# The last head's inverse read back through a second DMA queue

## The chip, the cores and the metric

One Trainium2 chip, all 8 of its cores. Every core runs the same program on its own 64 positions of the sequence and on all the positions before them; the cores do not talk to each other. The metric is the device time of the slowest core in microseconds (us), as the median over runs.

## The reference

An encoder of two layers over 512 positions of 1024 features, in float32. Layer 0 mixes positions by a gated DeltaNet, layer 1 by sliding-window attention. The part that the change touches, cut to its core:

```python
# layer 0: per head (8 heads) and per chunk of 64 positions
lower = where(strict, (k * beta) @ k.T * decay, 0)
a_mat = lower + eye(CHUNK)
u, w = triangular_solve(a_mat, [v * beta, k * beta * exp(g)])
for n in chunks:                               # the recurrence over the chunks of a head
    v_new = u[n] - w[n] @ state
    o = q_dec[n] @ state + attn[n] @ v_new
    state = state * exp(g_last[n]) + k_dec[n].T @ v_new
# each layer: mixer, then MLP, then a gated per-layer embedding
h = h + square(relu(rmsnorm(h) @ w_up)) @ w_down
h = h + (p @ w_proj) * sigmoid(rmsnorm(h) @ w_gate)
```

## The kernel before

**Weights.** All matrices stand in HBM as 104 pieces of 1 MB (128 partitions of 8 KB). SyncE (`load_piece`, L174 to L194) loads them in a fixed order, each as two DMAs of 512 KB (128 rows of 4 KB), into a ring of places in SBUF: 8 places in the DeltaNet stage, 18 from the MLP of layer 0 on. Before each piece SyncE waits until the piece that had the place has been used (`tile_done`, counted by TensorE). All DMAs of the kernel are issued by SyncE, so all stand in one queue, in program order.

**DeltaNet as a pipeline over heads.** Step i (0 to 9) works on four heads at once (`steps`): `a` = i gets its decay, Gram matrix and lower triangle; `c` = i - 1 gets its inverse finished; `b` = i - 2 runs the recurrence over its four tiles of 128 positions; `p` = i + 1 gets its keys. The order of the work on each engine is written out by hand: `dn_step_pe`, `dn_step_act`, `dn_step_dve`, `dn_step_pool`. The projections of later heads (and in steps 8 and 9 the products with the output matrix) are cut into units that `fill(place)` puts between the steps of the recurrence on TensorE.

**The inverse of a head** goes by way of HBM. VectorE makes the lower triangle (`low`), SyncE writes it to HBM and reads its 16x16 diagonal blocks back, one block a partition (`lower_sp`). VectorE inverts the blocks (`pairs_inverse`, then `blocks_inverse(2)`, `(4)`, `(8)`, then `blocks_out`, which tells `blk_ok`). SyncE (`blocks_sp`) writes the inverted blocks to HBM (2 DMAs, `blk_out`), waits until they have landed, and reads them back as 64x64 tiles: two DMAs of 64 KB for the inverse (`blk_in[0]`) and two for its transpose (`blk_in[1]`), each of 64 partitions x 4 tiles x 256 bytes. One step later TensorE's `lower(0)` (L1078) waits for `blk_in[0]` and `corner(0)` (L1101) for `blk_in[1]`; both stand in the middle of TensorE's list for the step, so all that stands behind waits too. Between the two stand a solve of the recurrence and, in step 8, one unit of the embedding's projection (`pp_unit`).

**Around the last head** (a = 7) SyncE's list is: lower triangle, three pieces, `p`, the blocks' write, the wait, the four read-backs, and then 12 more pieces and `x_own`, which already belong to the next stages. ScalarE's list in step 8 begins with the tanh of v (L895), the scaling of head 5's output (L1520), the tanh of q (L899) and of z (L905), and two copies of `pp` (L830); the tanh of q waits for GpSimd's convolution (L871).

**The MLP of layer 0** runs over 8 groups of 512 hidden features. ScalarE's list for a group (`copies_act`) is: rounded copies of the next group's up-weights (`up_hi_act`), of this group's second down-weights (`down_hi_act`, L1699, which waits until TensorE has used the copy before), the square of the transposed hidden values into `Y` (L1977, `y_in`), and a rounded copy of half of it (`y_hi_act`). TensorE's products with the first down-weights wait for `y_in`; those with the second (`down_parts_pe`) for the remainders that VectorE (`down_lo_dve`, `y_lo_dve`) and GpSimd (`down_lo_pool`) make of these copies.

Of the kernel before, what the change touches and what calls it, by code (L numbers as in the profile page):

```python
# [30 lines left out]
HEADS_A = 8  # L31
# [10 lines left out]
GROUPS = FF // S  # L42
# [26 lines left out]
K_, V_, Q_, Z_ = range(4)  # L69
# [57 lines left out]
def hybrid_trunk(nc, x, x_own, p_own, pos_own, prev_bias, panels, gate_w, cols_a, conv_cols, dn_a_log, dn_dt_bias,  # L127
                 kv_bias, q_bias, out_bias, sink_cols, norm_final, out):
    ctx = ExitStack()
    with ctx:  # L130
# [231 lines left out]
        blk_out = [sem(f"blk_out{w}") for w in range(2)]  # L362
        blk_in = [sem(f"blk_in{w}") for w in range(2)]
# [330 lines left out]
        def half_tiles(w, h):  # L694
            d = invD.ap()[w].rearrange("(t h j) r -> t h (j r)", t=NT, h=2)[:, h, 0:CH * CH]
            return d.rearrange("t (p c) -> p t c", c=CH)
# [4 lines left out]
        def diagonal(d, width=P):  # L701
            return d[:, :, 0:B16 * width].rearrange("w b (r c) -> b w r c", c=width)[:, :, :, 0:B16]
# [9 lines left out]
        def blocks_sp(sp, a):  # L712

            sp.wait_ge(blk_ok, a + 1)
            for w in range(2):
                if a:

                    sp.wait_ge(blk_in[w], 32 * a)
                sp.dma_start(diagonal(invD.ap(), CH)[:, w], blk[0:NB, w, 0:B16 * B16].rearrange("b (r c) -> b r c", c=B16)).then_inc(blk_out[w], 16)
            for w, dst in enumerate((inv[a % 2], invT[a % 2])):  # L720
                sp.wait_ge(blk_out[w], 16 * a + 16)
                for h, r in enumerate(blockOf):
                    sp.dma_start(dst[r], half_tiles(w, h)).then_inc(blk_in[w], 16)

        def dn_sp(sp):
            sp.wait_ge(blank_ok, 1)
# [174 lines left out]
        def tanh_z_act(act, h):  # L901
            src = projected(act, Z_, h)
            if h:
                act.wait_ge(zf_ok, h)
            nc.scalar.activation(tanhZ, src[:, 0:P], ACT.Tanh, scale=0.5).then_inc(tanh_z, 1)  # L905
# [271 lines left out]
        def dn_step_act(act, b, c, a, p):  # L1177

            c_ = nc.scalar

            def q_part():
                if b is None:
                    return
                act.wait_ge(r_ok, 3 * b + LAST_T)
                if b:
                    act.wait_ge(otr_done, b)
                c_.activation(oTok[:], bank[BW][:, P:2 * P], ACT.Copy, scale=gate[:, b, EG_, LAST_T:NT]).then_inc(oq_ok, 1)

            def squares_of_out():
                if b is None:  # L1190
                    return
                act.wait_ge(o_ok, b + 1)
                c_.activation(yF[:], oTok[:], ACT.Square, accum_out=os4[:, 0:1]).then_inc(osq_ok, 1)

            def inverse(l):
                if c is None:
                    return
                act.wait_ge(xtr_done, NG * c + l + 1)
                if l < NG - 1:
                    c_.copy(invT[c % 2], compact[BZ]).then_inc(xtr_ok, 1)  # L1200
                else:
                    r0, r1 = blockOf
                    c_.copy(solT[c % 2][r1, :, r1], compact[BZ][r1])
                    c_.copy(solT[c % 2][r0, :, r0], compact[BZ][r0]).then_inc(xtr_ok, 1)

            if a is not None:
                act.wait_ge(dec_done, a + 1)
                c_.activation(decT, t4(bank[BY]), ACT.Exp).then_inc(dec_ok, 1)
            if c == 0:
                tanh_z_act(act, c)  # L1210
                tanh_v_act(act, c)
                tanh_q_act(act, c)
            elif c is not None:
                tanh_v_act(act, c)
                if b:
                    normed_out_act(act, b - 1)
                tanh_q_act(act, c)
                tanh_z_act(act, c)
            elif b:
                normed_out_act(act, b - 1)  # L1220
            if c == HEADS_A - 1:
                pp_act(act, 0)
                pp_act(act, 1)
            if a == 0:

                tanh_k_act(act, p)
                split_hi_act(act, a + 2, K_)
                taps_v_act(act, a)
                squares_k_act(act, p)
                decayed_keys_act(act, p)  # L1230
                taps_q_act(act, a)
                split_hi_act(act, a + 1, V_)
                return
            if a is not None and a + 2 < HEADS_A:
                split_hi_act(act, a + 2, K_)
            if a == 1:
                taps_k_act(act, p)
                taps_v_act(act, a)
                inverse(0)
            else:  # L1240
                inverse(0)
                if p is not None:
                    taps_k_act(act, p)
            inverse(1)
            q_part()
            if p is not None:
                tanh_k_act(act, p)
                split_hi_act(act, a + 1, V_)
            if a is not None and a != 1:
                taps_v_act(act, a)  # L1250
            squares_of_out()
            if p is not None:
                squares_k_act(act, p)
            if a == HEADS_A - 1:
                taps_q_act(act, a)
            if c is not None:
                squares_q_act(act, c)
            if p is not None:
                decayed_keys_act(act, p)
            if a is not None and a != HEADS_A - 1:  # L1260
                taps_q_act(act, a)

        def dn_step_dve(dve, b, c, a, p):
# [72 lines left out]
            def pairs_inverse():  # L1336
                if a is None:
                    return
                dve.wait_ge(low_in, 16 * a + 16)
                v.tensor_copy(xt[:, 1:B16 * B16:2 * B16 + 2], lb[:, 1:B16 * B16:2 * B16 + 2])  # L1340
                dve.drain()
# [63 lines left out]
            solved(1)  # L1405
            if a is not None and a + 2 < HEADS_A:
                split_lo_dve(dve, a + 2, K_)
            if a == HEADS_A - 1:
                pairs_inverse()
                blocks_inverse(2)  # L1410
            advance(1)
            residual(2)
            if a == HEADS_A - 1:

                grown(0)
                silu_v_dve(dve, c)
                masked(1)
                blocks_inverse(4, sides=(0,))
                solved(2)
                blocks_inverse(4, sides=(1,))  # L1420
                advance(2)
                grown(1)
                blocks_inverse(8, sides=(0,), ends=(0,))
                residual(3)
                blocks_inverse(8, sides=(0,), ends=(1,))
                masked(2)
                blocks_inverse(8, sides=(1,), ends=(0,))
                solved(3)
                grown(2)
                blocks_inverse(8, sides=(1,), ends=(1,))  # L1430
                blocks_out()
                advance(3)
            else:
                grown(0)
                if c:
                    silu_v_dve(dve, c)
                masked(1)
                solved(2)
                pairs_inverse()
                blocks_inverse(2)  # L1440
                advance(2)
                grown(1)
                blocks_inverse(4, sides=(0,))
                residual(3)
                blocks_inverse(4, sides=(1,))
                masked(2)
                if a == 0:
                    gate_z_dve(dve, a)
                solved(3)
                if a and p is not None:  # L1450
                    silu_k_dve(dve, p)
                if a == 0:
                    split_lo_dve(dve, a + 1, V_)
                blocks_inverse(8, sides=(0,))
                grown(2)
                advance(3)
                blocks_inverse(8, sides=(1,))
                blocks_out()
                scaled_values()
                if a and p is not None:  # L1460
                    split_lo_dve(dve, a + 1, V_)
            if a == HEADS_A - 1:
# [502 lines left out]
        def copies_act(act, i, u):  # L1965

            for g in range(GROUPS):
                if u == U_HALVES:
                    hid_free(act, i, g)
                    nc.scalar.copy(hid[:, g % 2, :], bank[UP[g % 2]]).then_inc(hid_ok, 1)  # L1970
                else:
                    if g + 1 < GROUPS:
                        up_hi_act(act, g + 1, 0)
                        up_hi_act(act, g + 1, 1)
                    down_hi_act(act, g)
                    y_free(act, i, g)
                    nc.scalar.activation(Y[:, g % 2].rearrange("p k t -> p (k t)"), bank[HT[g % 2]], ACT.Square).then_inc(y_in, 1)  # L1977
                    y_hi_act(act, g)


# [470 lines left out]
```

## Time and profile before

| | |
|---|---|
| median of 3 runs (all) | 554.67 us (554.02, 554.67, 555.43) |
| profiled execution, its time and its span | 553.53 us; span 551.8 us (slowest core, core 4) |
| TensorE busy | 489.5 us (89%) |
| VectorE, ScalarE, GpSimd busy | 282.0, 215.0, 220.2 us |
| DMA | 119.27 MB, mean 216 GB/s, all but instruction loads in one queue (q1) |

The profile is of one execution. Its own time is 1.7 us above its span. Times below count from the first instruction of core 4. The DeltaNet stage ends near 297 us, layer 0 near 418 us, attention near 461 us. An entry such as `[3.78 <-DVE state L1289]` behind an instruction is the idle time of its engine just before it, and what ended that. PEclk is the granted clock of TensorE as a share of full speed: 1.00 is 2.4 GHz, 0.50 is 1.2 GHz.

### The profile page before, as it was taken

How to read it: one execution, taken by the hardware profiler on the slowest of the kernel's cores; microseconds unless marked ns; L12 is line 12 of the kernel's file. 1: busy time of each engine (PE TensorE's matmuls, PEld its weight loads, DVE VectorE, ACT ScalarE, POOL GpSimd, SP SyncE). 2: the span in 40 equal slices, each digit the busy share in tenths (PEclk: the TensorE clock that was granted, in tenths of full speed). 3: DMA queues.
4: the chain of work that ended last, by engine and by line, in shares of the span. 5: the costliest groups of instructions: out<-in, count | busy, mean ns of one | idle time of the engine just before them, and what ended most of it. 6: DMA issues, size and time to landing. Idle time of an engine off the chain costs nothing.

```text
span 551.8 us, 8416 instructions; the slowest of 8 cores (540.7 to 551.8 us)
## 1 busy us (share of the span) xinstructions
PE 489.5 (89%) x2984; PEld 323.7 (59%) x2984; DVE 282.0 (51%) x606; ACT 215.0 (39%) x501; POOL 220.2 (40%) x276
## 2 busy tenths in 40 slices
PE   0899778999999999969899999999898958999982
PEld 0656657787878787847565677776543323444430
DVE  0745747686868685836444955655214252101134
ACT  4648415172727272704114655563212042100022
POOL 3446466475757574723112866766202000000000
PEclk9999888999999999979999999999999978999998
DMA  6960443505050505071899999999989999999920
GB/s 175 275 195 21 155 120 97 174 18 186 18 184 13 188 15 185 6 233 62 224 321 325 341 339 329 341 318 325 352 268 294 343 394 351 323 314 346 351 107 19
DMA packets 58457, 119.27 MB, mean 216 GB/s; under 512 B 26096, under 2 KB 30576, under 8 KB 58416
## 3 DMA queue, kind: packets, MB, share of 16 engines
q1 hardware_dynamic: 58416, 118.73, 66.8%
q8 instruction: 24, 0.39, 0.3%
q14 instruction: 17, 0.14, 0.1%
HBM read 115.57 MB, written 3.15 MB: 215 GB/s over the span
## 4 chain that ended last, share of the span: by engine, by line
PE 38%; issue 36%; POOLq 6%; POOL 6%; DVE 5%; DMA 5%; ACT 2%; DVEq 2%; ACTq 0%; SPq 0%
PE psum L202 9%; PE psum L232 6%; PE psum L233 6%; PE psum L234 6%; PE psum L1119 2%; POOL tapsV L871 2%; POOLq L874 2%; PE psum L1078 2%; PE psum L1101 2%; PE psum L1004 2%; PE psum L1013 1%; DMA lowBlk<-low_blocks 1%; DVEq L1363 1%; PE psum L989 1%; POOLq L1509 1%
## 5 line engine op out<-in xcount | busy, mean ns | idle before, releaser
L1790 POOL TENSOR_TENSOR rs<-ms,small 128x1 f32<-128x1 f32 (+1 forms) x6 | 3.3, 546 | 145.8 <-DVE ms L1783 145.8
L232 PE MATMUL psum<-aH,wH 128*128 128x512 f32 x104 | 48.1, 462 | 3.2 <-DVE lowRaw L223 3.2
L871 POOL TENSOR_TENSOR tapsK<-tapsK 128x511 f32<-128x511 f32 (+2 forms) x24 | 30.6, 1291 | 40.8 <-ACT tapsK L844 39.6
L202 PE MATMUL psum<-wRawMore,X 128*64 128x512 f32 (+1 forms) x136 | 46.0, 597 | 0.0
L871 POOL TENSOR_TENSOR tapsV<-tapsV 128x511 f32<-128x511 f32 (+2 forms) x24 | 34.4, 1445 | 28.4 <-ACT tapsV L844 27.2
L233 PE MATMUL psum<-aH,lowRaw 128*128 128x512 f32 x104 | 42.4, 407 | 0.0
L234 PE MATMUL psum<-aL,wH 128*128 128x512 f32 x104 | 42.1, 405 | 0.0
L202 PE MATMUL psum<-wRaw,X 128*64 128x512 f32 (+1 forms) x120 | 36.7, 628 | 0.0
L202 PE MATMUL psum<-aQ,wRaw 128*128 128x132 f32 (+1 forms) x256 | 34.7, 280 | 0.4 <-ACT tapsV L844 0.4
L202 PE MATMUL psum<-wRawMore,Y 128*64 128x512 f32 (+1 forms) x120 | 34.8, 594 | 0.0
L202 PEld LDWEIGHTS psum<-aQ,wRaw 128*128 128x128 f32 x256 | 31.4, 192 | 1.7 <-issue 1.0
L1952 DVE TENSOR_SCALAR hidT<-psum 128x256 f32<-128x256 f32 x8 | 3.4, 424 | 52.8 <-PE psum L1886 52.8
L202 PEld LDWEIGHTS psum<-wRawMore,X 128*64 128x64 f32 (+1 forms) x136 | 16.0, 152 | 21.2 <-issue 20.3
L202 PE MATMUL psum<-wRaw,Y 128*64 128x512 f32 (+1 forms) x72 | 23.9, 596 | 2.6 <-ACT Y L1977 2.6
L1691 POOL TENSOR_TENSOR lowRawMore<-wRawMore,wHi 128x512 fp32r<-128x512 f32 x9 | 23.5, 2616 | 5.4 <-ACT wHi L1680 5.4
L844 ACT ACTIVATE tapsV<-psum,convCols 128x512 f32<-128x512 f32 (+3 forms) x32 | 19.3, 686 | 15.4 <-PE psum L234 15.0
L1970 ACT COPY hid<-psum 128x512 f32<-128x512 f32 x8 | 4.7, 585 | 52.8 <-PE psum L202 52.8
L232 PEld LDWEIGHTS psum<-aH,wH 128*128 128x128 f32 x104 | 20.8, 200 | 6.1 <-issue 3.6
L202 PEld LDWEIGHTS psum<-wRaw,X 128*64 128x64 f32 (+1 forms) x120 | 12.8, 153 | 19.2 <-issue 18.4
L202 PEld LDWEIGHTS psum<-wRawMore,Y 128*64 128x64 f32 (+1 forms) x120 | 13.8, 150 | 16.8 <-issue 15.3
L234 PEld LDWEIGHTS psum<-aL,wH 128*128 128x128 f32 x104 | 20.4, 196 | 4.8
L228 POOL TENSOR_TENSOR lowRaw<-wRaw,wH 128x512 fp32r<-128x512 f32 x13 | 17.3, 1330 | 14.2 <-ACT wH L218 13.9
(318 smaller groups left out, 1172.1 us busy)
## 6 DMA issues: line engine op xcount, KB each, us to landing
wRaw<-in_panels SPq DMA_DIRECT2D x114, 512.0 KB, 11.6
wRawMore<-in_panels SPq DMA_DIRECT2D x94, 512.0 KB, 15.6
low_blocks<-work SPq DMA_DIRECT2D x8, 256.0 KB, 2.4
work<-in_x SPq DMA_DIRECT2D x3, 512.0 KB, 6.7
xScaled<-inv_blocks SPq DMA_DIRECT2D x16, 64.0 KB, 3.8
inv<-inv_blocks SPq DMA_DIRECT2D x16, 64.0 KB, 3.1
gdw<-in_x SPq DMA_DIRECT2D x1, 512.0 KB, 8.8
inv_blocks<-blk SPq DMA_DIRECT2D x16, 32.0 KB, 1.9
```

What stands on the lines that cost most here:

```text
L202: return nc.tensor.matmul(o, x, w, start=first, stop=last)
L228: nc.gpsimd.tensor_tensor(part_source(j, D // 2, D, low_raw), part_source(j, D // 2, D), wH[:, j % NS, D // 2:].bitcast(F32), ALU.subtract ...
L232: nc.tensor.matmul(o, wh, xh, start=first, stop=False)
L233: nc.tensor.matmul(o, wl, xh, start=False, stop=False)
L234: return nc.tensor.matmul(o, wh, xl, start=False, stop=last)
L844: last = nc.scalar.activation(tapsOf[kind][:, c, c:S], src[:, 0:S - c], ACT.Copy, scale=w)
L871: return g.tensor_tensor(buf[:, o, c], buf[:, o, c], buf[:, i, c], ALU.add)
L874: pool.drain()
L1004: nc.tensor.matmul(bank[BO][:, 0:P], solT[b % 2][:, n, :], rhs, start=True, stop=True).then_inc(xr_done, 1)
L1078: per_block(lambda t, r: nc.tensor.matmul(compact[BY][r, t], lowT[c % 2][r, t, r], inv[c % 2][r, t], start=True, stop=True)).then_inc(t_do ...
L1101: per_block(lambda t, r: nc.tensor.matmul(compact[BX][r, t], inverse_tr(l, r, t), tMask[r, t], start=True, stop=True)).then_inc(p_done, 1)
L1691: nc.gpsimd.tensor_tensor(low_raw(n)[:, LO:], raw(n)[:, LO:], wHi[:, half, LO:].bitcast(F32), ALU.subtract).then_inc(part_lo2, 1)
```

## The change

For the last head (a = 7) the four read-backs are no longer issued by SyncE: the loop is now a function `blocks_in(engine, a)`, which ScalarE calls in step 8 behind its tanh of z and ahead of its two copies of `pp`. ScalarE issues on a DMA queue of its own. SyncE goes on with the next weight pieces as soon as it has issued the blocks' write. For the other heads nothing of this changes. Four orders are changed too: on VectorE in step 7 the first two levels of the blocks' inverse move behind the update of the state, the residual and the first growth of head 6's inverse; in step 0 the remainder of head 1's value weights moves ahead of the 4x4 level; in step 1 the scaled values of head 0 move ahead of the last half of the 8x8 level; and on ScalarE, for the last group of layer 0's MLP, the square comes ahead of the copies of the down-weights.

```diff
@@ blocks_sp (SyncE), and a new function
                 sp.dma_start(diagonal(invD.ap(), CH)[:, w], blk[...]).then_inc(blk_out[w], 16)
+
+            if a != HEADS_A - 1:
+                blocks_in(sp, a)
+
+        def blocks_in(engine, a):
             for w, dst in enumerate((inv[a % 2], invT[a % 2])):
-                sp.wait_ge(blk_out[w], 16 * a + 16)
+                engine.wait_ge(blk_out[w], 16 * a + 16)
                 for h, r in enumerate(blockOf):
-                    sp.dma_start(dst[r], half_tiles(w, h)).then_inc(blk_in[w], 16)
+                    engine.dma_start(dst[r], half_tiles(w, h)).then_inc(blk_in[w], 16)
@@ dn_step_act (ScalarE)
                 tanh_q_act(act, c)
                 tanh_z_act(act, c)
+                if c == HEADS_A - 1:
+                    blocks_in(act, c)
@@ dn_step_dve (VectorE), a == 7
-            if a == HEADS_A - 1:
-                pairs_inverse()
-                blocks_inverse(2)
             advance(1)
             residual(2)
             if a == HEADS_A - 1:
                 grown(0)
+                pairs_inverse()
+                blocks_inverse(2)
                 silu_v_dve(dve, c)
@@ dn_step_dve, a < 7
                 blocks_inverse(2)
+                if a == 0:
+                    split_lo_dve(dve, a + 1, V_)
                 advance(2)
...
-                if a == 0:
-                    split_lo_dve(dve, a + 1, V_)
                 blocks_inverse(8, sides=(0,))
                 grown(2)
                 advance(3)
+                if a == 1:
+                    scaled_values()
                 blocks_inverse(8, sides=(1,))
                 blocks_out()
-                scaled_values()
+                if a != 1:
+                    scaled_values()
@@ copies_act (ScalarE), MLP of layer 0
-                    down_hi_act(act, g)
+                    if g + 1 < GROUPS:
+                        down_hi_act(act, g)
                     y_free(act, i, g)
                     nc.scalar.activation(Y[...], bank[HT[g % 2]], ACT.Square).then_inc(y_in, 1)
+                    if g + 1 == GROUPS:
+                        down_hi_act(act, g)
                     y_hi_act(act, g)
```

## Rows read from the trace of the kernel before

**Rows 1.** Busy time by stretch: us, engines' busy us, clock, DMA share, GB/s.
```profile
500.00:520.00 20.00, 20.00 (x99) 8.80 (x96) 1.70 (x4) 1.17 (x2) 0.00 (x0) 1.00 1.00 332
```
**Rows 2.** Waits of TensorE, 400 to 552 us: total, times, longest.
```profile
PE psum L1737 <- DVE h L1838: 5.1, 5, 1.4
```
**Rows 3.** The last weight DMAs (line L194, issues between 500 and 520 us).
```profile
L194 SPq DMA_DIRECT2D wRawMore<-in_panels x7: 483/1059/3302, 498.6 to 514.4; - x7
...
DMA to landing us min/median/max: 15.3/17.7/20.5
```
**Rows 4.** Timeline of TensorE, the last weight piece: start, duration, instruction.
```profile
539.48 1.94 PE L202 MATMUL psum<-wRawMore,X 128*64 128x512 f32 x8
```
**Rows 5.** Chain of waits around the last head's read-back: start, duration, what.
```profile
257.42 3.51 DMA inv_blocks<-blk
...
261.57 3.20 DMA inv<-inv_blocks
...
264.81 0.68 PE psum L1078 x16
...
268.49 0.61 PE psum L1101 x16
```
**Rows 6.** Timeline of VectorE in step 7.
```profile
241.71 0.16 DVE L1340 COPY blk<-lowBlk 32x8 f32<-32x8 f32 x1 [3.71 <-DMA lowBlk<-low_blocks]
...
247.82 0.42 DVE L1301 TENSOR_TENSOR xScaled<-psum,maskLev 128x256 f32<-128x256 f32 x1 [1.91 <-PE psum L1078]
```
**Rows 7.** Timeline of TensorE in steps 7 and 8.
```profile
238.85 0.49 PE L1013 MATMUL psum<-vNew,kDec 128*128 128x128 f32 x2
...
243.80 0.79 PE L989 MATMUL psum<-state,qk 128*128 128x128 f32 x2 [3.78 <-DVE state L1289]
...
263.28 0.49 PE L989 MATMUL psum<-state,work 128*128 128x128 f32 x2 [0.54 <-DVE state L1287]
```
**Rows 8.** Timeline of VectorE in steps 1 and 2.
```profile
91.60 0.67 DVE L1327 TENSOR_TENSOR vSc<-psum,kScale 128x512 f32<-128x512 f32 x1
...
94.93 0.34 DVE L1279 TENSOR_SCALAR vNew<-psum,cK 128x128 f32<-128x128 f32 x1
```
**Rows 9.** Timeline of TensorE in steps 1 and 2.
```profile
75.68 1.12 PE L1078 MATMUL psum<-xScaled,work 64*64 64x64 f32 x16 [3.71 <-DMA xScaled<-inv_blocks]
...
92.42 0.77 PE L1004 MATMUL psum<-vSc,xScaled 128*128 128x128 f32 x2 [2.01 <-DVE vSc L1327]
...
96.61 0.38 PE L1013 MATMUL psum<-vNew,kDec 128*128 128x128 f32 x2
```
**Rows 10.** Timeline of ScalarE and GpSimd at the start of step 8.
```profile
263.35 0.26 ACT L905 ACTIVATE tanhZQ<-psum 128x128 f32<-128x128 f32 x1
...
261.64 1.46 POOL L871 TENSOR_TENSOR tapsQ<-tapsQ 128x128 f32<-128x128 f32 x3
```
**Rows 11.** Read-back DMAs of the last head (line L723).
```profile
DMA to landing us min/median/max: 3.1/3.3/3.5
```
**Rows 12.** Timeline of SyncE behind the last read-back.
```profile
263.55 1.07 SPq L194 DMA_DIRECT2D wRaw<-in_panels  x2
...
264.67 7.64 SPq L194 DMA_DIRECT2D wRawMore<-in_panels  x10
```
**Rows 13.** Busy time by stretch, columns as in rows 1: behind an idle TensorE.
```profile
244.00:247.00 3.00, 3.00 (x27) 2.25 (x29) 1.28 (x3) 0.03 (x1) 0.00 (x0) 0.50 1.04 419
```
**Rows 14.** Timeline at the end of layer 0's MLP, all engines.
```profile
391.50 1.99 ACT L1699 CAST wHiDown<-wRaw 128x1024 fp32r<-128x1024 f32 x2 [8.36 <-PE psum L234]
393.39 0.59 ACT L1977 ACTIVATE Y<-psum 128x512 f32<-128x512 f32 x1
...
394.03 3.70 PE L202 MATMUL psum<-wRaw,Y 128*128 128x512 f32 x8 [2.63 <-ACT Y L1977]
...
395.19 1.49 DVE L1721 TENSOR_TENSOR YL<-Y,YH 128x256 fp32r<-128x256 f32 x1
...
397.17 0.80 PE L232 MATMUL psum<-wHiDown,YH 128*128 128x512 f32 x1
```

## The prediction

> **What bounds the kernel now.** I read the stretches of time first, then the waits of TensorE and the weights' last DMAs, then the chain of waits through the last head, and last the timelines around each edit. The second half looks bound by DMA: between 500 and 520 us the DMA engines are busy all the time at 332 GB/s [rows 1]. It is not. In the list of TensorE's waits from 400 us on no row names a DMA of weights, and the longest in total is 5.1 us for a residual on VectorE [rows 2]. The last weight DMAs are issued at 514.4 us and land 15.3 to 20.5 us behind their issue, so by 534.9 us at the latest [rows 3]; TensorE begins the last piece at 539.48 us [rows 4]. The ring simply keeps DMA full ahead of TensorE. So weights that come earlier buy nothing in this trace, and the chain of instructions through TensorE sets the end: what happens to TensorE's list in the DeltaNet stage comes out at the end one for one.
>
> In that chain the last head's inverse stands with its round trip through HBM [rows 5]: the blocks' write is issued at 257.42 and has landed 3.51 us later; the read-back that ends the wait is issued at 261.57 and lands 3.20 us later, at 264.77; `lower(0)` starts at 264.81 and `corner(0)` at 268.49, 3.68 us behind it. The other two read-backs have landed by then and delay nothing.
>
> **Order in step 7: a gain of 3.8 us up to the read-back.** VectorE stood 3.71 us before the first copy of the pairs, waiting for the diagonal blocks to come back from HBM [rows 6]. Behind that copy stood the update of the state, whose input TensorE had ready when the product at 238.85 ended; TensorE therefore stood idle 3.78 us, until 243.80 [rows 7]. Now state, residual and growth run inside VectorE's wait; the pairs still start at 241.71, and three instructions fewer stand between them and the blocks' end. The later wait of 1.91 us for TensorE [rows 6] goes too. I take 3.8 us, TensorE's gap, for everything in steps 7 and 8 that hangs on it: below 3.3 only if VectorE's list is the next bound, above 4.4 only if also the slow clock behind the gap counts (below). Next late is VectorE itself with the 4x4 and 8x8 levels.
>
> **Orders in steps 0 and 1: a gain of 1.3 us.** In step 1 TensorE waited 2.01 us for the scaled values, made at 91.60 [rows 8, 9]. They now come before the last products of the 8x8 level, and the wait goes. What is late next is VectorE's `vNew`: its list before it is as long as before, so it still ends at 94.93 + 0.34 = 95.27, and the product that needs it moves from 96.61 to about 95.3 [rows 8, 9]: 1.3 us. The price is that head 1's blocks end 0.67 us later, one instruction [rows 8]; its read-back then has less cover. Bounds: 2.0 (the whole wait) and 0. In step 0 TensorE gets head 1's value weights earlier, but it then stands before the first head's read-back, at 75.68, after an idle 3.71 us [rows 9]: the gain is lost there, 0.
>
> **The read-back on ScalarE.** Here two things are lost. First, ScalarE reaches it late: its tanh of z ends at 263.35 + 0.26 = 263.61, behind the convolution on GpSimd that ends at 261.64 + 1.46 = 263.10 [rows 10], while SyncE began at 257.42 + 3.51 = 260.93. All of this moves 5.1 us (3.8 + 1.3) ahead, so ScalarE issues at 258.5; the blocks' write, issued at 252.3, has landed by 255.8, so this semaphore costs nothing. Behind the waiting ScalarE stand only the two copies of `pp`, which nothing ahead of `lower(0)` needs. Undisturbed, the pair would land as before 264.77 - 260.93 = 3.84 us behind the start: at 262.3.
>
> Second, it is not undisturbed. In the kernel before, a read-back took 3.1 to 3.5 us [rows 11], and the engines held nothing else then: the first weight DMA behind it was issued at 263.55 [rows 12]. Now SyncE issues weights from about 253 on, at the pace of the ten that took 7.64 us [rows 12], or 0.76 us each, while 332 GB/s moves one (512 KB) in 1.6 us. At 258.5 some seven are issued and about three have moved: every DMA engine has weights waiting, and will until far behind the read-back. [...] A read-back DMA is 64 x 4 rows of 256 bytes, 16 for each of the 16 engines; a weight row of 4096 bytes takes an engine 4096 x 16 / 332 GB/s = 0.20 us [rows 1]; so each read-back DMA takes 16 x 0.20 = 3.15 us. The first pair lands at 258.5 + 3.3 [rows 11] + 2 x 3.15 = 268.1, the second at 274.4. `lower(0)` is then at 268.1, and `corner(0)`, which could follow 3.68 us later, waits for the second pair: 274.4 where it was 268.49, 5.9 us later. Everything behind it in steps 8 and 9 is the same list, and moves with it.
>
> [...]
>
> **The clock.** Behind the idle 3.78 us of step 7 the granted clock was 0.50, the level of 1.2 GHz, from 244 to 247 us [rows 13], with TensorE busy all that time: 1.5 us of its work lost. That idle time goes. In its place TensorE will stand before `lower(0)`, from 263.28 + 0.49 - 5.1 = 258.7 [rows 7] on: nearly as long even undisturbed. In my case the slow stretch lies inside the wait for the second pair and costs nothing; in the others it costs 1.5 us.
>
> **End of layer 0's MLP: a gain of 0.4 us.** TensorE stood 2.63 us, to 394.03, for the square, which stood behind ScalarE's copies of 391.50 (1.99 us) [rows 14]. Its input was there before the copies, so the square leaves the path. But the products with the second half, which began at 397.17, need VectorE's remainder, which ends at 395.19 + 1.49 = 396.68 and stands behind the same copies: they begin at 396.7. Of 2.63 us, 0.4 to 0.5 is left; below 0 only if the copies start later, and they do not.
>
> **Sum.** For the profiled execution, 553.53 us (span 551.8 and 1.7 around it): + 5.9 - 0.4 = 559.0. The median of the runs shown is 1.14 us above this execution, so I forecast 554.67 + 5.5 = 560.2 us. A shift of 0.3% (1.7 us) is about what a measurement of this kernel can tell from no change.
>
> **Rivals.** (1) The engines alternate by whole DMAs: a turn costs one weight DMA, 1.6 us. The first pair lands at 258.5 + 3.3 + 2 x 1.6 = 265.0, the second at 268.2; `corner(0)` comes 3.68 us behind `lower(0)` and 1.5 us for the clock, at 270.2. That is 1.7 later, less 0.4: 556.0 us. For it: a DMA's rows stand together in its queue. Against it: the small packets that the profile shows. [...]
>
> (2) On the other side: the second queue's rows pass at once, since 16 rows of 256 bytes are little beside a weight row. The pair lands at 262.3, 2.5 us earlier than before; less 0.4; the clock takes back up to 1.5. That is 551.8 to 553.3, say 552.5 us. It decides from a second pair landed before 266 us on the old axis, which leaves `corner(0)` no wait. [...] Against it: rows 1 and 12, the backlog.
>
> (3) The weights bind after all, and the head start of some 10 us (from 263.55 to about 253) comes out at the end: 544 us. Against it: rows 2 to 4.
>
> **Chances.** Forecast 0.47; rival 1 0.24 (of which 0.07 over 0.3%); rival 2 0.27 (of which 0.09 within 0.3%); rival 3 0.02. So slower 0.54, same 0.26, faster 0.20. The forecast's own range is 557 to 563: turns cost less if an engine at times has no weights ready, more if the slow clock comes back behind the second wait. The range over the cases, 552.0 to 562.5, leaves out the fast end of rival 2, rival 3 and the forecast's top.
>
> **What the profile after would show.** Step 7: no idle 3.78 us on TensorE, the blocks' write about 5 us earlier. Read-back: ScalarE's four issues behind the tanh of z near 258.5; landing over 9 us for the first pair and over 15 us for the second would bear out alternation by rows, 6 us rival 1, under 4 us rival 2. The wait of TensorE before L1101 should be named by the transposed read-back. MLP: L1977 right behind the transposes, and a wait of under 2 us before L232. I would be wrong if TensorE waits for weights anywhere, or if `corner(0)` is not later than 268.5 us.

## The result, and the profile after

The changed kernel takes 566.47 us (median of 4 runs, 564.07 to 577.72) beside 555.05 us for the kernel before (4 runs, 554.02 to 558.03). The ratio is 1.0212, with a 95% interval of 1.0158 to 1.0265: slower by 11.8 us (2.12% of 555; by the interval 8.8 to 14.7). The forecast was 560.2 us with a range up to 562.5. So the direction was right, the size half of what came, and the time lies outside the range. Ratios here leave out executions in which cores of one half of the chip ran at a lower clock, and so does the table below for (e) of e10; medians of all runs include them, so for the experiments I give ratios.

The profiled execution took 567.47 us, its span 565.7 us on core 4, the same core as before (551.8 us): 13.9 us more. I begin where the chain of waits of before had the round trip [rows 5]. The timelines of SyncE and ScalarE after (start, duration, engine, line, operation; `SPq` and `ACTq` issue DMAs):

```profile
254.81 1.89 SPq L719 DMA_DIRECT2D inv_blocks<-blk  x2
256.74 0.97 SPq L194 DMA_DIRECT2D wRaw<-in_panels  x2
257.75 8.33 SPq L194 DMA_DIRECT2D wRawMore<-in_panels  x10
...
259.14 0.31 ACT L904 ACTIVATE tanhZQ<-tapsQ 128x128 f32<-128x128 f32 x1 [1.01 <-POOL tapsQ L876]
259.23 0.63 ACTq L728 DMA_DIRECT2D inv<-inv_blocks  x1
259.36 0.26 ACT L910 ACTIVATE tanhZQ<-psum 128x128 f32<-128x128 f32 x1
259.89 2.93 ACTq L728 DMA_DIRECT2D inv<-inv_blocks  x3
```

The blocks' write is issued 2.6 us earlier than before, the weights go on at 256.74, and ScalarE issues the first read-back at 259.23. The read-back's longest landing time, from the view of its line, was 3.5 us before [rows 11]; now it is

```profile
DMA to landing us min/median/max: 2.4/2.7/19.6
```

(minimum and median are those of the other heads, which SyncE still issues). TensorE's timeline shows what that does to `lower(0)` and `corner(0)`, which stood at 264.81 and 268.49 [rows 5]:

```profile
273.83 1.12 PE L1083 MATMUL psum<-inv,work 64*64 64x64 f32 x16 [13.28 <-DMA inv<-inv_blocks]
...
281.41 0.68 PE L1106 MATMUL psum<-xScaled,inv 64*64 64x64 f32 x16 [2.38 <-DMA inv<-inv_blocks]
```

`corner(0)` is 12.9 us late by the chain of rows 5, and 13.0 by the timeline of before, in which it starts at

```profile
268.42 0.68 PE L1101 MATMUL psum<-xScaled,inv 64*64 64x64 f32 x16
```

The waits of TensorE from 414 us on name no weights, and their first row repeats rows 2 to the tenth:

```profile
PE psum L1746 <- DVE h L1847: 5.1, 5, 1.4
```

So what is late at `corner(0)` is late at the end, and the head start of the weights (256.74 in place of 263.55 [rows 12]) buys nothing. The remaining 0.9 us of the 13.9 come at the end of layer 0's MLP. The square goes ahead of the copies, and TensorE no longer waits for it; but the second half of the products comes behind a wait for the remainder, and then runs slowly (timeline, and busy time by stretch with the columns of rows 1):

```profile
408.17 1.48 DVE L1730 TENSOR_TENSOR YL<-Y,YH 128x256 fp32r<-128x256 f32 x1
...
409.75 0.47 PE L232 MATMUL psum<-wHiDown,YH 128*128 128x512 f32 x1 [1.94 <-DVE YL L1730]
```
```profile
410.30:413.30 3.00, 3.00 (x8) 2.30 (x7) 0.75 (x1) 0.00 (x0) 0.00 (x0) 0.50 1.02 259
```

On the axis of before, 13.0 us earlier, L232 begins at 396.75, 0.42 us ahead of rows 14. Then the granted clock is 0.50 for 3 us.

**One core is not enough.** All cores run one program, but their stages do not take the same time. The table is read from the timelines of all 8 cores of the profiled execution of each kernel: means in us of (a) the last lower triangle's write to the blocks' write, (b) blocks' write to first read-back issue, (c) blocks' write to `lower(0)`, (d) blocks' write to `corner(0)`, (e) `corner(0)` to the end.

| kernel | a | b | c | d | e | ratio to before (95%) |
|---|---|---|---|---|---|---|
| before | 20.2 | 2.5 | 6.6 | 10.5 | 284.5 | 1 |
| changed | 18.2 | 5.5 | 18.4 | 26.6 | 285.7 | 1.0212 (1.0158, 1.0265) |
| e1 read-back only | 19.9 | 5.8 | 18.7 | 26.9 | 285.6 | 1.0328 (1.0271, 1.0384) |
| e2 orders only | 17.7 | 2.4 | 6.5 | 10.1 | 284.0 | 0.9903 (0.9866, 0.9940) |
| e3 weights held | 17.9 | 5.8 | 9.7 | 15.3 | 285.1 | 1.0014 (0.9973, 1.0056) |
| e4 rows of 128 B | 17.3 | 5.8 | 26.9 | 33.0 | 284.4 | 1.0307 (1.0265, 1.0350) |
| e5 rows of 1 KB | 17.8 | 5.6 | 14.8 | 20.8 | 284.9 | 1.0112 (1.0032, 1.0193) |
| e6, e12 step 7 only | 17.3 | 2.3, 2.6 | 6.3, 6.5 | 10.0, 10.5 | 284.0, 286.0 | 0.9895, 0.9959 (below) |
| e7 MLP order only | 20.3 | 2.0 | 6.3 | 10.2 | 284.1 | 1.0016 (0.9981, 1.0051) |
| e8 DeltaNet orders | 17.4 | 2.1 | 6.3 | 10.2 | 284.7 | 0.9934 (0.9900, 0.9968) |
| e9 held, issued early | 17.2 | 2.8 | 8.1 | 13.7 | 286.2 | 0.9971 (0.9914, 1.0028) |
| e10 two pieces | 17.3 | 5.8 | 12.4 | 18.3 | – | 1.0032 (0.9990, 1.0075) |
| e11 without step 0 | 17.5 | 2.8 | 6.7 | 10.5 | 286.3 | 0.9920 (0.9882, 0.9957) |

### The profile page after: what moved, and what is told of

Its sections match the earlier page's. It is cut to its first block, busy times and chain, and to the rows that moved or that the text cites. A ratio compares the mean times of both kernels' runs of the same rounds, so it can differ in the third digit from the quotient of the medians.

```text
span 565.7 us, 8416 instructions; the slowest of 8 cores (557.4 to 565.7 us)
## 1 busy us (share of the span) xinstructions
PE 491.5 (87%) x2984; PEld 324.7 (57%) x2984; DVE 281.3 (50%) x606; ACT 215.0 (38%) x501; POOL 220.4 (39%) x276
## 3 DMA queue, kind: packets, MB, share of 16 engines
q10 hardware_dynamic: 1088, 0.26, 0.2%
HBM read 115.57 MB, written 3.15 MB: 210 GB/s over the span
## 4 chain that ended last, share of the span: by engine, by line
issue 38%; PE 33%; POOLq 7%; POOL 7%; DMA 6%; DVE 4%; ACT 2%; DVEq 1%; ACTq 1%; SPq 0%
PE psum L202 8%; PE psum L232 5%; PE psum L234 5%; PE psum L233 5%; DMA inv<-inv_blocks 3%; POOLq L879 2%; POOL tapsV L876 2%; PE psum L1124 2%; PE psum L1106 1%; PE psum L1018 1%; PE psum L1083 1%; PE psum L1009 1%; POOLq L1518 1%; POOL lowRaw L228 1%; PE psum L994 1%
## 5 line engine op out<-in xcount | busy, mean ns | idle before, releaser
L232 PE MATMUL psum<-aH,wH 128*128 128x512 f32 x104 | 47.7, 459 | 3.5 <-DVE zF L933 3.5
L202 PEld LDWEIGHTS psum<-wRawMore,X 128*64 128x64 f32 (+1 forms) x136 | 16.0, 152 | 21.1 <-issue 20.3
L232 PEld LDWEIGHTS psum<-aH,wH 128*128 128x128 f32 x104 | 20.5, 197 | 6.4 <-issue 3.9
L202 PEld LDWEIGHTS psum<-wRaw,X 128*64 128x64 f32 (+1 forms) x120 | 12.8, 153 | 19.3 <-issue 18.5
L202 PEld LDWEIGHTS psum<-wRawMore,Y 128*64 128x64 f32 (+1 forms) x120 | 13.8, 150 | 16.8 <-issue 15.3
L232 PE MATMUL psum<-wHi,XH 128*128 128x512 f32 x56 | 22.7, 404 | 0.0
## 6 DMA issues: line engine op xcount, KB each, us to landing
wRaw<-in_panels SPq DMA_DIRECT2D x114, 512.0 KB, 11.2
```

What stands on the lines that cost most here:

```text
L202: return nc.tensor.matmul(o, x, w, start=first, stop=last)
L232: nc.tensor.matmul(o, wh, xh, start=first, stop=False)
```

## The experiments

The theory: the orders gain, and the read-back loses more, because on each DMA engine its rows alternate with the rows of the weights that SyncE no longer holds back. The rivals: ScalarE's lateness, a second queue that is slow by itself, harm from the orders, or a price by bytes or by whole DMAs.

**e1, the read-back alone.** Only `blocks_in(act, c)` of the change, on the orders of before.

```diff
                 tanh_z_act(act, c)
+                if c == HEADS_A - 1:
+                    blocks_in(act, c)
```

> The kernel before with the read-back of the last head alone on ScalarE, all orders as before. Contention theory (the rows of the read-back alternate with the weights' rows on each DMA engine): ScalarE issues at about 263.6 us, SyncE goes on with weights at about 259, the ten weight DMAs and x_own that fit into the ring stand ahead or beside, so the four read-backs land 10 to 20 us after issue and corner(0) starts at 281 to 286 instead of 268.5: +12.5 to +17 us, 567.5 to 572 us. Rival (what costs is only that ScalarE reaches the read-back later): ScalarE issues 2.7 us later than SyncE did, landing 3.5 us after issue: +2.7 us, 557.7 us.

Measured: +3.28%, 18.2 us, just above the range of the contention theory. (d) grows by 16.4 us. ScalarE's lateness is 3.3 of them (b).

**e2, the orders alone.** SyncE reads back for every head; all else as in the changed kernel.

```diff
-            if a != HEADS_A - 1:
-                blocks_in(sp, a)
+            blocks_in(sp, a)
...
-                if c == HEADS_A - 1:
-                    blocks_in(act, c)
```

> All changed orders, the read-back on SyncE ahead of the weights as before. Contention theory: the blocks' write is 2.6 us earlier as in the changed kernel's trace, the read-back lands 3.5 us after issue, corner(0) at about 266; the order at the end of the MLP loses 0.9 us: -1.7 us, about 553.3 us. By the prediction's steps (-5.1 us up to the read-back, -0.4 us for the MLP): 549.5 us. Rival (the orders themselves do the harm): 560 us or more.

Measured: -0.97%, or 5.4 us (interval 3.3 to 7.4). That is what the prediction's steps gave (549.5), and three times the 1.7 us that I expected from core 4 of the changed kernel. The two parts add up: 18.2 - 5.4 = 12.8 us beside the 11.8 of the whole change.

**e3, no weights beside the read-back.** ScalarE reads back as in the changed kernel; SyncE waits for the landing before it goes on.

```diff
+            else:
+                for w in range(2):
+                    sp.wait_ge(blk_in[w], 32 * a + 32)
```

> The changed kernel, but SyncE waits for all four read-backs of the last head to land before it goes on with weights: no other data is in the DMA engines while the second queue moves. Contention theory: the read-backs land 3.1 to 3.8 us after issue at 259.2, lower(0) near 263 to 264, corner(0) near 267: -0.8 us with the loss in the MLP, 553.5 to 554.5 us. Rival (the second queue or ScalarE's issue is slow by itself): landing still 10 us or more after issue, 563 us or more. [...]

Measured: +0.14%, no difference. (d) falls from 26.6 to 15.3: 11.2 us of the 16.0 are contention. The rival of a slow queue falls too: with nothing beside them ScalarE's four read-backs on core 3, the slowest, took

```profile
DMA to landing us min/median/max: 3.1/3.4/3.8
```

Of the other 4.8 us, 3.3 are ScalarE's lateness (b). Most of the rest is the clock: `corner(0)` comes 5.6 us behind `lower(0)`, not 3.8, and TensorE's slow stretch stands there in the busy times (core 3 again):

```profile
264.01 1.12 PE L1086 MATMUL psum<-inv,work 64*64 64x64 f32 x16 [3.55 <-DMA inv<-inv_blocks]
...
269.87 0.68 PE L1109 MATMUL psum<-xScaled,inv 64*64 64x64 f32 x16
```
```profile
263.00:266.00 3.00, 1.99 (x19) 1.85 (x20) 0.54 (x2) 0.57 (x1) 0.00 (x0) 0.50 0.25 56
266.00:269.00 3.00, 3.00 (x5) 1.09 (x4) 0.24 (x1) 0.00 (x0) 0.00 (x0) 0.54 0.70 124
```

**e5 and e4, fewer and more rows.** Same bytes, same backlog. In e5 a read-back DMA is 64 rows of 1 KB (a contiguous source, so the inverse's numbers are in wrong places); in e4 it is cut in two by columns, with rows of 128 bytes, and TensorE waits for the doubled number of DMAs (not in the cut below).

```diff
 e5
+                    n = NB * CROW // 2
+                    src = invD.ap()[w].rearrange("b r -> (b r)")[h * n:h * n + CH * NT * CH].rearrange("(p t c) -> p t c", t=NT, c=CH)
 e4
+                    for c in (slice(0, CH // 2), slice(CH // 2, CH)):
+                        engine.dma_start(dst[r][:, :, c], half_tiles(w, h)[:, :, c]).then_inc(blk_in[w], 16)
```

> The changed kernel with the last head's read-back in 64 rows of 1 KB per DMA in place of 256 rows of 256 bytes (the same bytes from the same places of HBM in another order, so the last head's inverse has its numbers in wrong places), backlog of weights as in the changed kernel. Row theory (one weight row goes ahead of each read-back row): 16 rows per engine in all in place of 64, so the last read-back lands 6 to 9 us after issue in place of 19.6, corner(0) at 267 to 270 in place of 281.4: 554 to 557.5 us. Rival (the read-back ends only with the backlog, or its bytes or its four DMAs count): no change to the changed kernel, 564 to 567 us.

> The changed kernel with each read-back DMA of the last head cut into two by columns: 8 DMAs with rows of 128 bytes, the same bytes, twice the rows (128 in place of 64 for each DMA engine). Row theory, with the two points measured (64 rows of 256 bytes: corner(0) 26.6 us behind the blocks' write; 16 rows of 1 KB: 20.8): lower(0), which needs 64 rows, starts about when corner(0) did, 25 to 27 us behind the write in place of 18.4; of the ring's weight rows some 60 per engine are left when the first read-back row moves, so the second half of the read-back passes faster, and corner(0) comes 29 to 32 us behind the write: +3 to +5 us on the changed kernel, 569 to 572 us. Rival (bytes count, or the read-back ends with the backlog): corner(0) at 26.6 as before, 566 us.

Measured: e5 +1.12%, 6.2 us, and e4 +3.07%, 17.0 us. In e4 the time is the expected one and (d) 1 us above it; in e5 the gain is large, but the time is some 4 us above the row theory's range: the longest landing time is 10.1 us on the profile's core, and the first row alone comes 4.4 us behind the issue there, no sooner than in the changed kernel (4.3 us on core 4), which has four times the rows. (c) is the cleanest reading, since `lower(0)` waits for half of the rows: in equal shares 8 for each of the 16 DMA engines in e5, 32 in the changed kernel, 64 in e4, and it starts at 14.8, 18.4 and 26.9 us. That is (26.9 - 14.8) / 56 = 0.22 us a row, about one weight row (0.20 us, from rows 1). It is a mean: from 8 to 32 rows it is 0.15 us a row, from 32 to 64 it is 0.27. The bytes were the same in all three, and the changed kernel and e5 have the same four DMAs, so neither bytes nor the number of DMAs makes the price. That e5 also reads a contiguous source these runs do not separate from its longer rows.

The packets by queue show the turns themselves. A packet is a row, or one of the small ones of 4 bytes, of which there are 16 for each DMA: the 1088 packets of the four read-backs are 1024 rows of 256 bytes and 64 small ones. The view gives queue, kind: packets, MB, share of 16 engines; q1 is SyncE's, q10 ScalarE's. The changed kernel from 259.2 to 263.5 us, from 263.5 to 273.8, and from 273.8 to 281:

```profile
q1 hardware_dynamic: 305, 1.13, 91.1%
...
q1 hardware_dynamic: 879, 3.20, 90.9%
q10 hardware_dynamic: 817, 0.20, 8.8%
...
q1 hardware_dynamic: 678, 2.47, 96.3%
q10 hardware_dynamic: 271, 0.06, 4.1%
```

and e4 from 268.8 to 279.3 us, rows of half the size:

```profile
q1 hardware_dynamic: 838, 3.06, 91.9%
q10 hardware_dynamic: 836, 0.10, 6.3%
```

That is one packet of each in turn: 879 to 817, and 838 to 836. Without the small ones it is some 780 weight rows (3.20 MB in rows of 4096 bytes) beside 774 rows of 256 bytes. Equal counts would also come of equal batches in turn. The start times of the packets leave that out: of all distances between two starts of read-back rows in that stretch, 169 and 170 ns are found 308 and 235 times, where a distance between 10 and 160 ns is found some 60 times on average. That is one weight row (median 159 ns there) between two read-back rows; a batch would show the 18 ns that a read-back row itself takes. In e4 the distance is 164 to 165 ns, with rows of 13 ns. In the last stretch of the changed kernel the ratio is 2.5. That fits engines whose share of the read-back is done and which move weights alone, while TensorE waits for the rest: of the 64 small packets of q10 the last 16 come between 275.3 and 280.9 us. The views do not show the engines singly. In the first stretch ScalarE's queue moves nothing for 4.3 us after its first issue (3.9 to 4.8 us on the eight cores, 1.4 to 2.2 in e3). What holds the first row back is not shown.

**e10, two pieces only.** SyncE issues 4 weight DMAs, then waits for the read-back.

```diff
+                if n == STEP_LOADS[HEADS_A] + 2:
+                    for w in range(2):
+                        sp.wait_ge(blk_in[w], 32 * HEADS_A)
```

> The changed kernel, but SyncE issues only two weight pieces (4 DMAs, 32 rows for each DMA engine) behind the blocks' write and then waits until the last head's four read-backs have landed. Row theory: the 32 weight rows take some 6.4 us from about 4 us behind the write, so most of them have moved before the first read-back row, and the read-back goes nearly alone: corner(0) 15 to 18 us behind the write in place of 26.6 (without any weights it was 15.3), 554 to 558 us. Rival (any weights beside the read-back cost the whole price): corner(0) 22 us or more behind the write, 561 us or more.

Measured: +0.32%, 1.8 us, (d) 18.3. The price goes with the backlog. It is still 3.0 us above e3, which fits first rows of the read-back that come while the last weight rows move (longest landing 6.2 to 7.7 us on four of the cores, at most 4.5 in e3).

**e9, held and issued early.** As e3, with ScalarE's read-back at the head of its list of step 8.

```diff
+                if c == HEADS_A - 1:
+                    blocks_in(act, c)
                 tanh_v_act(act, c)
```

> As the run that holds the weights back, but ScalarE's read-back stands at the head of its list of step 8, ahead of its tanh of v, q and z, so it issues as soon as the blocks' write has landed: the second queue with neither contention nor ScalarE's lateness. If these two are all that the new queue costs: issue 3 to 3.5 us behind the write in place of 5.8, corner(0) 10.2 to 11.5 us behind the write in place of 15.3, and the time that of the orders alone, 548 to 551 us. Rival (the second queue is slower by itself): corner(0) still 13 us or more behind the write, 553 us or more.

Measured: -0.29%, no difference within its interval, (d) 13.7. By (d) the rival holds; by the trace it does not. Core 4, whose blocks' write was issued at 246.15: the landing time of ScalarE's four read-backs, then ScalarE's and TensorE's timelines.

```profile
DMA to landing us min/median/max: 2.5/2.5/2.7
```
```profile
248.37 2.63 ACTq L731 DMA_DIRECT2D inv<-inv_blocks  x4
...
251.59 0.39 ACT L1532 ACTIVATE oTok<-oTok,os 128x128 f32<-128x128 f32 x1
...
252.02 0.33 PE L959 MATMUL psum<-ident,oTok 128*128 128x128 f32 x1 [1.71 <-ACT oTok L1532]
...
254.89 3.09 PE L202 MATMUL psum<-wRaw,pT 128*128 128x512 f32 x4
```
```profile
255.00:258.00 3.00, 3.00 (x6) 1.27 (x6) 0.35 (x1) 0.00 (x0) 0.24 (x2) 0.61 0.92 333
```

The queue is as quick as SyncE's, whose four of the same head took 2.3 to 3.7 us on core 4 of e2. But the wait for the write and four issues (2.63 us) stand ahead of the scaling of head 5's output, which ScalarE begins at 251.59; TensorE waits 1.71 us for that (0.60 us on core 4 of e2), and behind this wait the clock is low (0.61). On core 4 that makes `corner(0)` 2.6 us later behind the blocks' write than in e2 (12.6 beside 10.0); over all cores it is 3.6 us, of which I read core 4 alone. SyncE did the issuing for nothing; ScalarE has work that TensorE waits for.

**e7, e8, e6, e12, e11, the orders apart.** e7 is before with the MLP's order alone; e8 is e2 without it; e6 and e12 are before with step 7's order alone; e11 is e2 without step 0's order. The cut shows step 7's.

```diff
 e6, e12 (VectorE, a == 7)
-                pairs_inverse()
-                blocks_inverse(2)
             advance(1)
             residual(2)
...
                 grown(0)
+                pairs_inverse()
+                blocks_inverse(2)
```

> The kernel before with the order at the end of layer 0's MLP alone. By the prediction's step: -0.4 us, 554 us. By the traces of the changed kernel: where the granted clock stays at 1.00 behind TensorE's new wait, the stretch from the norm of the MLP to the next norm takes 101.9 us in place of 102.7 (-0.8 us), where it falls to 1.2 GHz 103.5 (+0.8 us); both are to be found among the cores, and the time of the slowest core is within 0.3% of before. Rival (the order loses on every core): +0.9 us and no core at 101.9.

> The DeltaNet's orders alone: the read-back on SyncE, and ScalarE's order at the end of the MLP as in the kernel before. If the gain of the orders (ratio 0.990 with the MLP's order) is made in DeltaNet: 548 to 550 us, ratio 0.989 to 0.993; the mean over the cores of the time from the write of the last lower triangle to the blocks' write 17.5 to 18.2 us in place of 20.2. Rival (the MLP's order gave it): 553 to 555 us.

> The kernel before with the order of step 7 on VectorE alone. By the prediction's step: the blocks' write 3.8 us earlier, 550.5 to 551 us. By the traces of the other runs: the mean over the cores of the time from the write of the last lower triangle to the blocks' write is 17.2 to 18.2 us in place of 20.2, -2 to -3 us, 551.5 to 553.5 us, and step 1 as long as before (25 us between the second and the third write of a lower triangle). Rival (the gain of the orders came from steps 0 and 1): no change, 555 us.

> The kernel before with the order of step 7 alone, once more and with more rounds, since the first time left an interval of 0.973 to 1.006. If steps 0 and 1 and the MLP's order add nothing to step 7's order: 549 to 552 us, as the orders together, ratio 0.990 to 0.995. Rival (they add what the traces show, 1 us from steps 0 and 1 and up to 0.8 from the MLP): this one is 1 to 2 us behind the kernel of the same run that has them, 550 to 553 us.

> The kernel of all orders with the read-back on SyncE, without the order of step 0. Over the runs so far the time between the first two writes of a lower triangle is 21.3 us with the old order of step 0 and 21.9 with the new one, and between the second and the third 25.1 us with the old orders and 23.6 with the new. If step 0's order costs the 0.6 us and step 1's order gives the 1.5 us: 21.3 and 23.6 us here, 548 us, ratio 0.988 to 0.990. Rival (step 0's order, which makes head 1's weights earlier, gives the gain in step 1): 21.3 and 25 us, 549.5 to 551 us.

Measured: e7 +0.16% (same), e8 -0.66%, e6 -1.05% from two runs (interval 0.9734 to 1.0055) and e12, the same edit, -0.41% (0.9928 to 0.9989), e11 -0.80%. The gain of the orders is made in the DeltaNet stage. Step 7's order shortens (a) by 2.9 us alone, and by 2.5 to 2.8 in e2, e8 and e11. e12 is 2.2 us behind e11, which ran beside it, as its rival had it (the other orders add something), but the intervals overlap. What steps 0 and 1 add is small: between the first and the third write of a lower triangle the means over the cores are 45.8 to 47.0 us in the five kernels with the old orders (mean 46.4), 44.9 to 45.8 in the eight with both new ones (45.4), and 46.4 in e11. So both together give about 1.0 us; without step 0's order nothing is left, which speaks for the rival in e11's expectation, but the kernels' spread is as large. Which of the two gives it stays open.

The MLP's order gains at either level of the clock, and on some cores the clock takes more than that back. The stretch between the norms takes 102.6 to 102.7 us with the old order on 22 of 40 cores and 104.0 to 104.4 on 16 (two near 105.7); with the new one 101.9 to 102.0 on 32 of 72, 103.4 to 103.6 on 39, and once 103.1, at the full clock. The levels are the clock's: on the 18 long ones of the old order it is 0.50 to 0.77 in the 2.5 us behind TensorE's wait for the square, on the 39 of the new one 0.50 to 0.68 behind the wait before L232, and on all others 1.00 there. So the order gains 0.7 us at either level. Core 5 of the changed kernel had the same pause as core 4 above (1.94 us) and kept its clock:

```profile
399.62 0.47 PE L232 MATMUL psum<-wHiDown,YH 128*128 128x512 f32 x1 [1.95 <-DVE YL L1730]
```
```profile
399.90:402.20 2.30, 2.30 (x11) 1.88 (x10) 0.75 (x1) 0.00 (x0) 0.00 (x0) 1.00 1.00 307
```

Why one core's clock falls and the other's does not, these rows do not show. It fell on 39 of 72 cores with the new order and on 18 of 40 with the old one, too close to tell apart; the means are 103.4 and 102.8, 0.6 us less.

The orders with SyncE's read-back beat both kernels: e2, e11 and e8 at 0.990 to 0.993, whose intervals overlap.

## Why the prediction was right or wrong

- **What bounds it: right.** No wait of TensorE on the profiled cores names a DMA of weights, before or after, and (e) is 285.7 us after, 284.5 before.
- **Alternation by rows, a weight row ahead of each read-back row as in the sum: right**, and rivals 1 to 3 fell. Rival 1 had longer turns: here a turn was one row, 169 to 170 ns from one read-back row to the next. Without weights beside the read-back 11.2 us of the price go (e3). The backlog was there, later than estimated: at ScalarE's first issue on core 4, where some seven weight DMAs were to be issued and about three moved, four were issued (2.1 MB) and at most 0.22 MB had moved, and at the first row of the read-back nine were issued (4.7 MB) and at most 1.35 MB had moved. SyncE's queue held the engines for 91.1% of their time from 259.2 to 263.5 us, both queues together for 99.7% from 263.5 to 273.8 and for all of it up to 281, and SyncE's alone for 99.9% from 281.3, behind the last landing, to 284.
- **The price of the read-back: the step that failed.** The mechanism held, the term was mis-sized. From blocks' write to `corner(0)` the prediction went from 11.1 to 22.1 us, 11.0 more; measured are 16.0 more as means over the cores, 15.6 on core 4, and 17.2 by the times (1.0212 / 0.9903 = 1.0312). ScalarE's lateness was sized well (issue 6.2 us behind the write forecast, 5.5 measured). What was missing is in the landing, 15.9 us behind the first issue by forecast and 21.1 measured (22.2 on core 4). First, the 3.3 us of an undisturbed DMA were taken for the start; under the backlog the first row alone came 4.3 us behind the issue, against 1.6 us in e3's rows. Second, the rows were put at 64 x 0.20 = 12.6 us; on core 4 they took 17.7, from 263.58 to the landing at 281.27. No run shows the 3.15 us that the sum has for a read-back DMA: these 17.7 us are 4.4 for each of the four. The turn of 0.20 us held as a mean over the engines up to 273.8 (10.3 us x 16 / 817), but not to the last landing: 1088 packets are, in equal shares, 68 for each of the 16 engines, 0.26 us each.
- **Order in step 7: right in kind, too large, and taken from one core.** 3.8 us were forecast; (a) falls by 2.8 to 2.9 us in e6, e8 and e12, and by 2.0 in the changed kernel. On core 4 of the changed kernel almost nothing came of it: TensorE's 3.78 us are gone, but the lower triangle's round trip took 7.7 us (6.6 before), the pairs waited for it, and with them the later levels and `masked(1)` (timelines of VectorE and TensorE, busy time by stretch):

```profile
240.68 0.16 DVE L1347 COPY blk<-lowBlk 32x8 f32<-32x8 f32 x1 [1.87 <-DMA lowBlk<-low_blocks]
...
243.56 1.12 PE L1106 MATMUL psum<-xScaled 64*64 64x64 f32 x16 [2.42 <-DVE xScaled L1308]
```
```profile
244.00:247.00 3.00, 3.00 (x22) 2.55 (x19) 2.63 (x8) 0.00 (x0) 0.00 (x0) 0.50 1.02 410
```

  The slow clock of rows 13 stands where it stood. On core 0, where the triangle came back in time, TensorE's longest wait between that write and the blocks' write was 0.50 us, and the stretch 17.1 us.
- **Steps 0 and 1: near in sum** (1.3 forecast, 1.0 over all kernels, where the kernels spread as much), the split unproven. Step 1's wait for `vSc` is gone on core 4, and the product behind `vNew` starts at 94.35, 2.3 us earlier than in rows 9; by the last triangle's write 2.1 us of it were left.
- **The clock: half right.** The wait before `lower(0)` did bring a clock of 0.50 (268 to 274 us on core 4), at no cost, since `corner(0)` waited anyway. That a pause in the MLP could bring it was not weighed: on core 4 the new one did. That the old pause had left core 4's clock alone was luck, for on 18 of 40 cores it brought 0.50 to 0.77.
- **End of the MLP: right up to L232, incomplete behind it.** L232 came 0.42 us earlier on core 4, and 0.4 on the others, as forecast. At the full clock another 0.3 us are gained from there to the next norm (6.2 us in place of 6.5), which the forecast did not have; on core 4 the clock made it 0.9 us longer in all.

On core 4 the misses add up: 2.5 us less gained ahead of the blocks' write (2.6, not 5.1), 4.6 more from there to `corner(0)`, 1.3 in the MLP, 8.4 us on top of 553.53 + 5.5: 567.4, beside 567.47. By the times it is simpler: the orders gave what was forecast (5.5, measured 5.4), the read-back cost 17.2 instead of 11.0. That the orders' sum came out is partly luck: it was read from one core, and the parts measured are 2.9, 1.0 and 0.6 us, 4.5 in sum, with an interval of 3.3 to 7.4 for the whole. The range was too narrow upward because it allowed for no more than one weight row of 0.20 us ahead of every row: that is a mean over the engines, and the late first row was not in it.

## What to carry to other kernels

Here a second queue took nothing off a transfer that had another queue's backlog beside it: `corner(0)` came 26.6 us behind the blocks' write, 10.1 with the read-back in the weights' own queue and ahead of them (e2). For an estimate of such a case count the rows that one engine has to move for it, put one foreign row ahead of each (169 to 170 ns from row to row here), add the delay of the first (4.3 us here), and allow for more than the mean (0.26 us a row to the last landing, not 0.20). If a small latency-bound transfer must run beside a stream, hold the stream for it (15.3 us in e3) or give it few large rows (20.8 in e5); here some 6 us without weights (257.42 to 263.55 before) cost nothing: no wait of TensorE there names weights. Size a gain on all cores, not on the one that the profile's page shows, and check the clock behind every wait that is removed or made.

## What the runs showed of the hardware

- Two hardware queues alternated row by row at both row sizes: beside weight rows of 4096 bytes, packets went 817 to 879 with rows of 256 bytes and 836 to 838 with rows of 128, and rows of the second queue started 169 to 170 ns and 164 to 165 ns apart.
- Beside a full queue the first row of a second one came 4.3 us after its issue (none before 263.5 us, issue at 259.23), and 1.6 us with empty engines (e3, issue at 259.92).
- Issuing got slower as well: a read-back DMA took SyncE 0.6 us and ScalarE 0.63 to 0.64 us (e9, core 4) with empty engines, ScalarE 0.63 to 1.15 us in the changed kernel, and seven of e4 12.15 us.
- After the same pause of 1.94 and 1.95 us the granted clock was 0.50 on one core and 1.00 on another; it fell on 39 of 72 cores.
- TensorE's clock stands in the trace as a share of full speed, and what the prediction and the expectation of e7 call 1.2 GHz is its 0.50: the 16 products of `lower(0)` took 1.12 us at 0.50 (changed kernel, core 4) and 0.68 at 1.00 (before).
- Weight DMAs that stood behind one another in SyncE's queue landed one after another: before, those issued from 263.55 to 267.35 us at 269.05, 271.41, 273.80, 275.75, 276.43, 279.58 and 280.19. The next two landed in the other order (issued 267.85 and 268.66, landed 283.89 and 283.46).
